# A decoder block on 8 Trainium2 cores: the conv gate's projection turned around and placed between the halves of the keys

## The chip, the cores and the metric

One Trainium2 chip, all 8 NeuronCores, one program on each. The time is device microseconds of the slowest core. Each core has a matrix engine (PE, whose loads of stationary operands the profile lists as PEld), VectorE (DVE), ScalarE (ACT), GpSimd (POOL) and a queue for transfers (SP). Three runs of the kernel before have a median of 335.85 us (335.51 to 337.12).

## What is computed

A hybrid decoder block for 512 tokens of width 1024, in float32:

```python
h = rms_norm(x, rms_mix_g)
q, k, v, g_ret, u_val, u_gate, gate_a, gate_b = np.split(h @ w_in, [256, 512, 1024, 1536, 2048, 2560, 3584])
a = (silu(g_ret) * group_norm(retention(rot(q), rot(k), v))) @ w_ret_proj
c = conv31(u_val * sigmoid(u_gate)) + dw_b          # causal, one filter of 31 taps per channel
b = silu(layer_norm(c)) @ w_conv_proj + b_conv_proj
x = x + (sigmoid(gate_a) * a + sigmoid(gate_b) * b) @ w_out
x = x + peer(rms_norm(x))                           # per token: 8 heads x 16 experts, from a table of 16384
out = rms_norm(x)
```

The expert part matches a query against two sets of 128 keys per head, takes the best 16 experts, gathers their rows of `peer_u` and `peer_v`, and weighs them.

## The kernel before

**Work split.** Each core makes 64 tokens of the output. For the retention and the convolution it needs tokens before its own, so it reads a window of 512 tokens (`xw`) of which the last 64 are its own. Nothing passes between cores.

**Order.** Each engine has its own program, written out by hand, and waits on semaphores. `JOBS` numbers PE's jobs in order; PE adds one to `pe_done` at each job's end, and others wait for a job's number (`done`). PSUM has 8 banks of 512 floats; jobs take them in a ring and a bank must have been freed (`start`). `LOADS` is the order of the weight loads: 34 loads of 1 MB each on SP's queue, each into a slot (`LOAD_SLOT`) of the on-chip memory, issued when the job that read the slot last is done. So SP issues loads in order, and one that waits holds back all behind it.

**First half, the mixers.** PE transposes the window of x (`XT`, four tiles of 128 tokens with two parts each; the last tile first) and VectorE copies it out as `xT`, with eight chunks of 128 channels. Then come, in PE's order: `Q` (query projection), `UV` (the conv's value), the other windows, `CS` (rotary tables), `UG` (the conv's gate), `K` (keys, two halves of 8 matmuls over all 512 tokens), `GR` and `GA` (retention gate and gate A), `SC` (scores, needs rotated keys `krot` and query `qz`), `G` (xr times the masked scores `scm`, the state seen through the retention), `CM` (channel mean of the convolution), `RO` (retention output), `GB` with `CV` (variance) and `YT` between its parts, `PA` and `PB` (projections of both branches), `WO`. `Q`, `UV` and `UG` have the weights as stationary side: for the gate 32 matmuls, four groups of channels by eight chunks, each with 96 token columns moving (the 64 own tokens and the taps before them). The result stands with channels on partitions, as the convolution wants it.

**VectorE's order.** Copies of `xT`; `conv_in("UG")` scales the gate by each token's inverse root mean square (`rrow`); ScalarE takes the sigmoid in place (`sg`); VectorE multiplies value and gate into `cpad`. Then 31 taps of 4 instructions each (`tap`), in a fixed order with other work: taps 0 to 2, the rotation of the query (`qraw`, `qtmp`, `qrot`, `qz`), taps 3 to 19, the masking of the scores (`scm`, four instructions, one per 128 tokens), taps 20 to 30, and the sums behind `CM`. PE's `G` waits for `scm`. GpSimd rotates the keys: for each half two products (`ktmp`), then `krot`.

**Second half, the experts.** PE computes the queries of four stages (`QT0` to `QT3`), matches them with the keys' table (`keyT`), VectorE ranks the scores and hands out expert numbers (`TI`), and GpSimd issues 62 gathers of 1 MB and 4 of half that, each into one of 8 slots of `rows`. For each gathered tile VectorE takes the dot products with the token's row that PE has spread (`BC`), ScalarE the GELU, and PE adds the weighted rows (`V`) and so frees the slot for the gather eight tiles on. The first gather can be issued when the first stage's ranking is done, behind the whole first half.

Of the kernel before, what the change touches and what calls it, by code (L numbers as in the profile page):

```python
# [30 lines left out]
TAPS = 31
CW = 96
# [18 lines left out]
ALU = mybir.AluOpType  # L51
ACT = mybir.ActivationFunctionType
# [27 lines left out]
ROWP_AT, N_ROWP = offsets(ROWP)  # L80


LOADS = [("Q", 0), ("UV", 0), ("UV", 1), ("UG", 0), ("UG", 1), ("K", 1)]
LOADS += [(job, part) for job, n in [("GR", 2), ("GA", 4)] for part in range(n)] + [("RO", 0), ("RO", 0)]
LOADS += [(job, part) for job, n in [("GB", 4), ("PA", 2)] for part in range(n)] + 2 * [("PB", 1)] + 4 * [("WO", 1)]
LOADS += [(f"QT{s}", part) for s in range(STAGES) for part in range(2)]
FIRST_LOAD = {}
# [3 lines left out]
LATE_SLOTS = 8  # L91
G_SLOTS = 8
Z_SLOTS = 8
WARM = (4, 9)
SINGLES = 4
BATCHES = [range(g, g + 2) for g in range(0, TILES - SINGLES, 2)] + [range(g, g + 1) for g in range(TILES - SINGLES, TILES)]


JOBS = [("XT", 2 * WT - 2), ("XT", 2 * WT - 1), ("Q", 0), ("RB", 0), ("UV", 0), ("UV", 1)]
JOBS += [("XT", i) for i in range(2 * WT - 2)] + [("CS", 0), ("CS", 1)] + [("UG", 0), ("UG", 1), ("K", 0), ("K", 1), ("GR", 0), ("GR", 1)]  # L100
JOBS += [("GA", i) for i in range(4)] + [("SC", 0), ("SC", 1)] + [("G", i) for i in range(4)] + [("CM", 0), ("RO", 0)]
JOBS += [("GB", 0), ("CV", 0), ("GB", 1), ("GB", 2), ("YT", 0), ("GB", 3)]
JOBS += [("PA", 0), ("PA", 1), ("PB", 0), ("PB", 1), ("MT", 0), ("MT", 1), ("WO", 0), ("WO", 1)]
JOBS += [("HT", 0), ("HT", 1), ("QT0", 0), ("QT0", 1), ("FX", 0), ("FX", 1), ("FS", 0), ("FS", 1), ("MS", 0)]
# [20 lines left out]

SLOT_KB = [64 + 8 * w for w in range(W_SLOTS)] + [16, 24, 32, 0]
SLOT_OPEN = {10: ("GR", 0), 11: ("GR", 0), 12: ("SC", 1), 13: ("G", 3)}
LOAD_SLOT = [0, 1, 2, 3, 4, 5, 6, 7, 8, 9, 0, 1, 2, 3, 4, 5, 10, 11, 8, 9, 0, 1, 6, 7, 12, 13, 2, 3, 4, 5, 0, 1, 6, 7]
LOAD_AFTER, LOAD_NTH = [], []
for _i, _w in enumerate(LOAD_SLOT):  # L130
    _same = [i for i in range(_i) if LOAD_SLOT[i] == _w]
# [36 lines left out]
def build(nc, xw, weights, table, keys, consts, params, rowp, rope, out):  # L168
# [3 lines left out]
    def at(name, shape, kb, dt=F32):  # L172
        return nc.alloc_sbuf_tensor_at(name, shape, dt, offset=base + int(kb * KB))
# [4 lines left out]
    xT = at("xT", [P, DC, SEQ], 16)  # L178
# [37 lines left out]
    def more(name, shape, dt=F32):  # L216
        n = 4
        for s in shape[1:]:
            n *= s
        t = at(name, shape, top[0], dt)  # L220
        top[0] += (n + 31) // 32 * 32 / KB
        return t
# [3 lines left out]
    picked = at("picked", [P, TOPK, NCAND], top[0], BF16)  # L226
    equal = at("equal", [P, RANKS, CAND_8], top[0])
    val = more("val", [P, CH, CW])
    sg = more("sg", [P, CH, CW])
    cpad = more("cpad", [P, CH, CW])  # L230
    qraw = more("qraw", [P, 2, T])
    qrot = more("qrot", [P, 2, T])
# [2 lines left out]
    cacc = more("cacc", [P, CH, T])  # L235
# [26 lines left out]
    rrow = more("rrow", [P, P])  # L262
# [6 lines left out]
    ssq, r2, rst3 = small[:, 0:4], small[:, 4:8], small[:, 8:9]  # L269
# [31 lines left out]
    def sem(name):  # L301
        return ctx.enter_context(nc.semaphore(name))
# [12 lines left out]
    sq_done, rt3_done, kraw_done, sg_done, hs_done = (sem(n) for n in ("sq_done", "rt3_done", "kraw_done", "sg_done", "hs_done"))  # L315
# [2 lines left out]
    qrow_done, qT_done, sc_done, exp_done, gelu_done = (sem(n) for n in ("qrow_done", "qT_done", "sc_done", "exp_done", "gelu_done"))  # L318
    sqf_done, rtf_done, fin_act = sem("sqf_done"), sem("rtf_done"), sem("fin_act")

    warm_in, ones_in, qraw_done, val_done, ug_done = (sem(n) for n in ("warm_in", "ones_in", "qraw_done", "val_done", "ug_done"))
    xT_done, r2_done, diag_done, rb_done, hT_done, qz_done, conv_done, scm_done = (sem(n) for n in ("xT_done", "r2_done", "diag_done", "rb_done", "hT_done", "qz_done", "conv_done", "scm_done"))
    cc_done, cvar_done, gvar_done, cn_done, yrow_done, mix_done = (sem(n) for n in ("cc_done", "cvar_done", "gvar_done", "cn_done", "yrow_done", "mix_done"))
    x1_done, hnT_done, rst1_done, hn_done, lo_done, exp_in, spread_done = (sem(n) for n in ("x1_done", "hnT_done", "rst1_done", "hn_done", "lo_done", "exp_in", "spread_done"))
# [61 lines left out]
    def _(pe):  # L386
        def start(job):

            for b, uses in zip(BANK[job], USES[job]):
                if uses:  # L390
                    pe.wait_ge(bank_free[b], uses)
            return bank(job)

        def end(mm):
            mm.then_inc(pe_done, 1)

        def weights_in(load):
            pe.wait_ge(w_in[LOAD_SLOT[load]], 16 * LOAD_NTH[load])

        def columns(job, parts, rhs, n):  # L400

            b = start((job, 0))
            for part in range(parts):
                load = FIRST_LOAD[job] + part
                if job == "Q":
                    pe.wait_ge(q_left_in, 16)
                else:
                    weights_in(load)
                for j in range(2):
                    if job == "Q" and j == 1:  # L410
                        weights_in(load)
                    t = 2 * part + j
                    w = w_slot(load, 2)[:, j, :].rearrange("p (c m) -> p c m", c=DC)
                    for c in range(DC):
                        mm = pe.matmul(b[:, t * n:(t + 1) * n], w[:, c, :], rhs[:, c, :], start=(c == 0), stop=(c == DC - 1))  # L415
                end(mm)

        def project_part(job, lhs, chunks, parts, n, part):

            b = start((job, 0)) if part == 0 else bank((job, 0))  # L420
            load, per = FIRST_LOAD[job] + part, chunks // parts
            weights_in(load)
            w = w_slot(load, per)
            for q in range(per):
                c = part * per + q
                for half in range(2):
                    mm = pe.matmul(b[half * T:(half + 1) * T, 0:n], lhs(c), w[:, q, half * n:(half + 1) * n],  # L427
                                   start=(c == 0), stop=(c == chunks - 1))
            end(mm)
# [55 lines left out]
        for w in range(2):  # L485
            b = start(("CS", w))
            end(pe.matmul(b, thin_rope[:, 2 * SEQ:], thin_rope[:, w * SEQ:(w + 1) * SEQ], start=True, stop=True))
        columns("UG", 2, xT[:, :, SEQ - CW:], CW)

        load = FIRST_LOAD["K"]  # L490
        weights_in(load)
        pe.wait_ge(xT_done, 2 * WT)
        for j in range(2):
            b = start(("K", j))
            w = w_slot(load, 2)[:, j, :].rearrange("p (c m) -> p c m", c=DC)
            for c in range(DC):
                mm = pe.matmul(b, w[:, c, :], xT[:, c, :], start=(c == 0), stop=(c == DC - 1))  # L497
            end(mm)
        def own(c):
            return hT[:, c, T:]  # L500

# [29 lines left out]
        def channel_sum(job, src):  # L531
            b = start((job, 0))
            end(pe.matmul(b[:, 0:2 * P], mean512[:, :], wide(src[:, :, :]), start=True, stop=True))

        pe.wait_ge(pair_done, 3)
        pe.wait_ge(conv_done, TAPS * CH)
        channel_sum("CM", cacc)

        b = start(("RO", 0))
        pe.wait_ge(hs_done, DC)  # L540
        for part in range(2):
# [158 lines left out]
    def _(act):  # L700
        def copy_out(job, dst, func=ACT.Copy, n=512):
            done(act, job)
            return act.activation(dst, bank(job)[:, 0:n], func)  # L703

        def free(job, copied, count=1):

            act.wait_ge(copied, count)
            act.sem_inc(freed(job), 1)
# [16 lines left out]
        for w in range(2):  # L725
            copy_out(("CS", w), cs[:, w, :]).then_inc(cs_done, 1)
            free(("CS", w), cs_done, w + 1)
        act.wait_ge(ug_done, 1)
        act.activation(wide(sg[:, :, :]), wide(sg[:, :, :]), ACT.Sigmoid).then_inc(sg_done, 1)
        for j in range(2):  # L730
            copy_out(("K", j), kraw[:, j, :]).then_inc(kraw_done, 1)
            free(("K", j), kraw_done, j + 1)
        copy_out(("GR", 1), wide(gs[:, :, :]), ACT.Silu, n=2 * P).then_inc(gs_done, 1)
        free(("GR", 0), gs_done)
        copy_out(("GA", 3), sa[:, :], ACT.Sigmoid).then_inc(sa_done, 1)
# [140 lines left out]
    def _(dve):  # L876
# [51 lines left out]
        for part in range(2):  # L928
            dve.tensor_tensor(hT[:, 4 * part:4 * part + 4, :], xT[:, 4 * part:4 * part + 4, SEQ - P:], bc(rrow[:, :], 1, 4), ALU.mult).then_inc(hT_done, 1)

        def conv_in(job, dst, signal):
            done(dve, (job, 1))
            dve.tensor_tensor(dst[:, :, :], bank((job, 0))[:, 0:CH * CW].rearrange("p (c n) -> p c n", c=CH), bc(rrow[:, P - CW:], 1, CH), ALU.mult).then_inc(signal, 1)
            free((job, 0), signal, 1)

        conv_in("UV", val, val_done)
        for tt in range(WT - 1):
            window(tt)
        conv_in("UG", sg, ug_done)
        dve.wait_ge(sq_done, WT)  # L940
        inverse_square(slice(0, WT - 1))

# [4 lines left out]
        dve.tensor_tensor(cmask[:, :, :], bc(rd[:, WT - 1, :], 2, T), bc(C("causal"), 1, H), ALU.mult).then_inc(cmask_done, 1)  # L947

        dve.wait_ge(val_done, 1)
        dve.wait_ge(sg_done, 1)  # L950
        after(dve.tensor_tensor(wide(cpad[:, :, :]), wide(val[:, :, :]), wide(sg[:, :, :]), ALU.mult))

        def tap(k):
            for ch in range(CH):
# [49 lines left out]
        m = []  # L1004
# [339 lines left out]
```

## Time and profile before

| | |
|---|---|
| median of 3 runs | 335.85 us (335.51 to 337.12) |
| the profiled execution, its time | 336.85 us |
| its spans, by core | 333.1 to 335.0 us |
| core 0 (the slowest): PE busy | 263.5 us, 79% |
| VectorE, ScalarE, GpSimd busy | 182.9, 56.2, 75.3 us |
| transfers of core 0 | 106.89 MB, mean 319 GB/s |
| of these gathers, by GpSimd's queue | 67.11 MB |
| of these weights and inputs, by SP's queue | 39.10 MB |

The times in the profile count from the first instruction of a core. The profiled execution's own time is longer than its span by what lies ahead of the first and behind the last instruction. A float32 matmul appears as two records (a transpose as one).

### The profile page before, as it was taken

The numbers are of one execution on the slowest core, as the hardware profiler recorded it, in microseconds if no ns is written. First come the engines' busy times: TensorE is split into PE (matmuls) and PEld (weight loads), VectorE is DVE, ScalarE is ACT, GpSimd is POOL, SyncE is SP. The second block draws the span as 40 slices with busy tenths as digits, with TensorE's granted clock in tenths as the row PEclk, the third lists the DMA queues.
The fourth block names the chain that finished last, engine by engine and source line by source line (L and its number), as shares of the span: only waits on it lengthen the run. The fifth ranks groups of instructions, "written<-read, shape, count | busy, mean of one in ns | idle before, by whom it ended". The sixth has DMA issues, their size and how long they took to land.

```text
span 335.0 us, 4603 instructions; the slowest of 8 cores (333.1 to 335.0 us)
## 1 busy us (share of the span) xinstructions
PE 263.5 (79%) x1604; PEld 126.2 (38%) x1604; DVE 182.9 (55%) x694; ACT 56.2 (17%) x113; POOL 75.3 (22%) x98
## 2 busy tenths in 40 slices
PE   8999999999999974858695697496976476676682
PEld 7898443885355542213232232121421121121120
DVE  2231999953222583796536874688533434434453
ACT  4142122123500242220004000030000000000003
POOL 2000053000210071241222244222234223322400
PEclk9999999999999998795879789967598987776878
DMA  7999999999999999999999999999999999999981
GB/s 175 314 330 331 328 335 328 322 335 324 343 332 332 335 341 329 334 315 340 317 335 339 338 336 329 329 330 348 319 316 337 338 331 321 346 335 330 338 282 44
DMA packets 16066, 106.89 MB, mean 319 GB/s; under 512 B 1798, under 2 KB 2310, under 8 KB 3756
## 3 DMA queue, kind: packets, MB, share of 16 engines
q0 software_dynamic: 9504, 67.11, 59.9%
q1 hardware_dynamic: 6252, 39.10, 35.7%
q10 hardware_dynamic: 288, 0.39, 0.4%
q8 instruction: 13, 0.21, 0.2%
q14 instruction: 9, 0.07, 0.1%
HBM read 106.33 MB, written 0.26 MB: 318 GB/s over the span
## 4 chain that ended last, share of the span: by engine, by line
DMA 44%; PE 37%; DVE 10%; issue 3%; SPq 2%; POOL 2%; ACT 1%; POOLq 0%; DVEq 0%; ACTq 0%
DMA rows<-table,idx 34%; PE psum L427 10%; PE psum L653 6%; DMA wslot<-weights 5%; DVE rows L1195 5%; DMA rows<-table,last_idx 5%; PE psum L523 4%; PE psum L497 4%; PE psum L442 3%; PE psum L644 3%; PE psum L415 2%; DVE picked L1140 2%; POOL rows L862 1%; PE psum L548 1%; PE psum L512 1%
## 5 line engine op out<-in xcount | busy, mean ns | idle before, releaser
L1195 DVE SCALAR_TENSOR_TENSOR rows<-rows,psum 128x1024 f32<-128x1024 f32 x64 | 78.1, 1221 | 68.7 <-DMA rows<-table,idx 63.8
L644 PE MATMUL psum<-hsplit,sel 64*128 64x512 f32 x256 | 53.3, 507 | 55.7 <-DVEq L890 55.4
L862 POOL DMA_INDIRECT rows<-table,idx x62 | 58.7, 946 | 152.3 <-PE psum L653 121.0
L653 PE MATMUL psum<-rows,wide_w 128*32 128x512 f32 x512 | 82.6, 773 | 1.7 <-DMA rows<-table,last_idx 1.7
L644 PEld LDWEIGHTS psum<-hsplit,sel 64*128 64x128 f32 x256 | 23.3, 219 | 98.5 <-DVEq L890 89.0
L804 ACT ACTIVATE ge<-dots 128x2 f32<-128x2 f32 (+1 forms) x34 | 6.9, 203 | 161.6 <-DVE rows L1195 161.5
L653 PEld LDWEIGHTS psum<-rows,wide_w 128*32 128x32 f32 x512 | 15.5, 129 | 45.1 <-issue 35.0
L960 DVE SCALAR_TENSOR_TENSOR cacc<-cpad,prm,cacc 128x64 f32<-128x64 f32 x120 | 30.2, 328 | 0.1
L415 PE MATMUL psum<-xT,wslot 128*128 128x96 f32 (+1 forms) x160 | 18.5, 276 | 1.0 <-DMA wslot<-weights 1.0
L415 PEld LDWEIGHTS psum<-xT,wslot 128*128 128x128 f32 x160 | 18.1, 192 | 2.1 <-issue 1.4
L427 PE MATMUL psum<-wslot,hT 128*64 128x512 f32 (+1 forms) x96 | 18.0, 524 | 0.0
L427 PE MATMUL psum<-wslot,hnT 128*64 128x256 f32 x128 | 15.5, 393 | 0.1
L1208 DVE TENSOR_TENSOR wide_w<-ge,gm 128x16 f32<-128x16 f32 (+1 forms) x34 | 6.4, 187 | 16.5 <-ACT ge L804 16.1
L845 POOL TENSOR_TENSOR ktmp<-kraw,cs 128x512 f32<-128x512 f32 x4 | 5.3, 1353 | 42.9 <-ACT kraw L703 42.9
L523 PE MATMUL psum<-scm,xr 128*128 128x256 f32 x64 | 14.0, 379 | 0.0
L497 PE MATMUL psum<-xT,wslot 128*128 128x512 f32 x32 | 13.9, 593 | 0.0
L523 PEld LDWEIGHTS psum<-scm,xr 128*128 128x128 f32 x64 | 12.2, 190 | 1.7
L427 PEld LDWEIGHTS psum<-wslot,hnT 128*64 128x64 f32 x128 | 8.9, 142 | 7.5 <-issue 3.2
L855 POOL CAST sel<-pair 128x64 fp32r<-128x64 f32 x16 | 2.9, 238 | 36.5 <-issue 36.5
L1140 DVE SCALAR_TENSOR_TENSOR picked<-cst,pf,cande 128x54 bf16<-128x54 f32 (+1 forms) x56 | 10.7, 255 | 0.0
L427 PEld LDWEIGHTS psum<-wslot,hT 128*64 128x64 f32 x96 | 6.7, 137 | 9.2 <-issue 8.1
L497 PEld LDWEIGHTS psum<-xT,wslot 128*128 128x128 f32 x32 | 6.0, 190 | 7.2 <-issue 7.2
(186 smaller groups left out, 224.9 us busy)
## 6 DMA issues: line engine op xcount, KB each, us to landing
wslot<-weights SPq DMA_DIRECT2D x33, 1024.0 KB, 23.7
xr<-xw SPq DMA_DIRECT2D x3, 512.0 KB, 15.4
wslot<-weights SPq DMA_DIRECT2D x2, 512.0 KB, 8.2
keyT<-keys SPq DMA_DIRECT2D x1, 1024.0 KB, 15.4
rows<-table,idx POOLq DMA_INDIRECT x62, 18.4
xr<-xw ACTq DMA_DIRECT2D x1, 256.0 KB, 3.5
xr<-xw SPq DMA_DIRECT2D x1, 256.0 KB, 3.4
cst<-consts SPq DMA_DIRECT2D x1, 173.0 KB, 15.5
```

The source lines that it names most:

```text
L415: mm = pe.matmul(b[:, t * n:(t + 1) * n], w[:, c, :], rhs[:, c, :], start=(c == 0), stop=(c == DC - 1))
L427: mm = pe.matmul(b[half * T:(half + 1) * T, 0:n], lhs(c), w[:, q, half * n:(half + 1) * n], start=(c == 0), stop=(c == chunks - 1))
L442: mm = pe.matmul(b[half * T:(half + 1) * T, 0:2 * P], lhs(c), w[:, half * HD + piece * 2 * P:half * HD + (piece + 1) * 2 * P], start=(fres ...
L497: mm = pe.matmul(b, w[:, c, :], xT[:, c, :], start=(c == 0), stop=(c == DC - 1))
L523: mm = pe.matmul(b[:, j * H * T:(j + 1) * H * T], xr[:, mt, c * P:(c + 1) * P], scm[:, mt, :], start=(mt == 0), stop=(mt == WT - 1))
L644: mm = pe.matmul(psum[:, BANK["BC", g][half], :], sel[tok, g % NT, :], hsplit[tok, part, :], start=(part == 0), stop=(part == 1))
L653: mm = pe.matmul(psum[q * 32:(q + 1) * 32, ACC, :], wide_w[:, g % Z_SLOTS, th, NT - 1 - n:NT - 1 - n + T // 2], rows[:, slot, 1, half * HD ...
L804: act.activation(ge[:, batch.start:batch.stop], dots[:, batch.start:batch.stop], ACT.Gelu).then_inc(gelu_done, 1)
L862: pool.indirect_dma_start(rows[:, g % G_SLOTS, :, :].rearrange("p a d -> p (a d)"), None, table, bass.IndirectOffsetOnAxis(idx[:, g // SNT ...
L960: ins = dve.scalar_tensor_tensor(cacc[:, ch, :], src, PR("dww", ch * TAPS + k), cacc[:, ch, :], ALU.mult, ALU.add)
L1140: n_k = step(dve.scalar_tensor_tensor(picked[:, k, 0:n], C("iota")[:, 0:n], pf[:, s, k:k + 1], cande[:, s, 0:n], ALU.is_equal, ALU.mult, a ...
L1195: dve.scalar_tensor_tensor(u, u, 1.0, psum[:, b:b + 2, :].rearrange("p b d -> p (b d)"), ALU.mult, ALU.mult, accum_out=dots[:, g:g + 1]).t ...
```

## The change

The keys' weights (one load) are moved ahead of the gate's two. PE's order becomes: first half of `K`, the gate, then three of eight chunks of `K`'s second half, four transposes of the gate (`GT`), and the other five chunks. The gate's projection now has `xT`'s last 128 tokens as stationary side and the weights moving, 512 channels wide: 8 matmuls, with tokens on partitions. As the tokens are on partitions, ScalarE does scale and sigmoid in one instruction out of PSUM, with `rst3` as the scale per partition; PE transposes the result back; VectorE multiplies it out of PSUM with the value. `conv_in("UG")` on VectorE is gone. The gate's weights are laid out by chunks (`chunks(u_gate, 4)`), `sg` becomes 128 x 512 and gets a place of its own. The slots of three later loads change places: the loads behind the gate's and the keys' slots still wait for these jobs, and the second half of `QT0` waits for a part of `GB` rather than for `RO`. `CM` moves from ahead of `RO` to behind it. The ring of banks shifts for all jobs in between.

```diff
-LOADS = [("Q", 0), ("UV", 0), ("UV", 1), ("UG", 0), ("UG", 1), ("K", 1)]
+LOADS = [("Q", 0), ("UV", 0), ("UV", 1), ("K", 1), ("UG", 0), ("UG", 1)]
+GATE_AT = 3
-JOBS += ... [("UG", 0), ("UG", 1), ("K", 0), ("K", 1), ("GR", 0), ("GR", 1)]
+JOBS += ... [("K", 0), ("UG", 0), ("UG", 1), ("GT", 0), ("K", 1), ("GR", 0), ("GR", 1)]
-JOBS += ... [("G", i) for i in range(4)] + [("CM", 0), ("RO", 0)]
+JOBS += ... [("G", i) for i in range(4)] + [("RO", 0), ("CM", 0)]
-LOAD_SLOT = [0, 1, 2, 3, 4, 5, 6, 7, 8, 9, 0, 1, 2, 3, 4, 5, 10, ...]
+LOAD_SLOT = [0, 1, 2, 3, 4, 5, 6, 7, 8, 9, 0, 1, 2, 4, 5, 3, 10, ...]
+    sg = at("sg", [P, CH * P], 56)
-    sg = more("sg", [P, CH, CW])
@@ tensor engine
-        columns("UG", 2, xT[:, :, SEQ - CW:], CW)
-
-        load = FIRST_LOAD["K"]
-        weights_in(load)
+        def key_half(j, chunks):
+            w = w_slot(FIRST_LOAD["K"], 2)[:, j, :].rearrange("p (c m) -> p c m", c=DC)
+            for c in chunks:
+                mm = pe.matmul(bank(("K", j)), w[:, c, :], xT[:, c, :], start=(c == 0), stop=(c == DC - 1))
+            return mm
+
+        weights_in(FIRST_LOAD["K"])
         pe.wait_ge(xT_done, 2 * WT)
-        for j in range(2):
-            b = start(("K", j))
-            w = w_slot(load, 2)[:, j, :].rearrange("p (c m) -> p c m", c=DC)
-            for c in range(DC):
-                mm = pe.matmul(b, w[:, c, :], xT[:, c, :], start=(c == 0), stop=(c == DC - 1))
+        start(("K", 0))
+        end(key_half(0, range(DC)))
+
+        b = start(("UG", 0))
+        for part in range(2):
+            load = FIRST_LOAD["UG"] + part
+            weights_in(load)
+            w = w_slot(load, HC)
+            for q in range(HC):
+                c = part * HC + q
+                mm = pe.matmul(b, xT[:, c, SEQ - P:], w[:, q, :], start=(c == 0), stop=(c == DC - 1))
             end(mm)
+
+        start(("K", 1))
+        key_half(1, range(GATE_AT))
+        pe.wait_ge(sg_done, 1)
+        transposes(("GT", 0), sg)
+        end(key_half(1, range(GATE_AT, DC)))
...
-        pe.wait_ge(pair_done, 3)
-        pe.wait_ge(conv_done, TAPS * CH)
-        channel_sum("CM", cacc)
         b = start(("RO", 0))
...
+        pe.wait_ge(pair_done, 3)
+        pe.wait_ge(conv_done, TAPS * CH)
+        channel_sum("CM", cacc)
         project_part("GB", own, DC, 4, HD, 0)
@@ scalar engine
-        act.wait_ge(ug_done, 1)
-        act.activation(wide(sg[:, :, :]), wide(sg[:, :, :]), ACT.Sigmoid).then_inc(sg_done, 1)
         for j in range(2):
             copy_out(("K", j), kraw[:, j, :]).then_inc(kraw_done, 1)
             free(("K", j), kraw_done, j + 1)
+            if j == 0:
+                done(act, ("UG", 1))
+                act.activation(sg[:, :], bank(("UG", 0)), ACT.Sigmoid, scale=rst3).then_inc(sg_done, 1)
+                free(("UG", 0), sg_done)
@@ vector engine
-        conv_in("UG", sg, ug_done)
...
         dve.wait_ge(val_done, 1)
-        dve.wait_ge(sg_done, 1)
-        after(dve.tensor_tensor(wide(cpad[:, :, :]), wide(val[:, :, :]), wide(sg[:, :, :]), ALU.mult))
+        done(dve, ("GT", 0))
+        dve.tensor_tensor(cpad[:, :, :], val[:, :, :], bank(("GT", 0)).rearrange("p (c n) -> p c n", c=CH)[:, :, P - CW:], ALU.mult).then_inc(cpad_done, 1)
+        free(("GT", 0), cpad_done, 1)
```

## Rows read from the trace of the kernel before

**Rows 1.** Windows of core 0: stretch, length, busy (instructions), granted clock, DMA share, GB/s.
```profile
0.00:10.00 10.00, 8.75 (x40) 7.46 (x40) 2.41 (x8) 5.17 (x7) 1.97 (x10) 1.00 0.82 196
10.00:117.00 107.00, 103.79 (x669) 68.04 (x667) 56.58 (x209) 25.01 (x43) 11.33 (x23) 1.00 0.99 330
```

**Rows 2.** First gather's issue in GpSimd's timeline, on cores 0, 3 and 4.
```profile
116.61 1.13 POOL L862 DMA_INDIRECT rows<-table,idx  x1 [23.62 <-DVE idx L1160]
...
120.44 1.14 POOL L862 DMA_INDIRECT rows<-table,idx  x1 [23.63 <-DVE idx L1160]
...
121.54 1.13 POOL L862 DMA_INDIRECT rows<-table,idx  x1 [23.64 <-DVE idx L1160]
```

**Rows 3.** Spans and mean granted clock by core.
```profile
core 0: 335.0 us, clock 0.884
...
core 3: 333.1 us, clock 0.884
core 4: 333.8 us, clock 0.884
```

**Rows 4.** Windows of core 4 around the start of its gathers.
```profile
120.00:122.00 2.00, 2.00 (x12) 0.79 (x8) 0.79 (x7) 0.38 (x1) 0.46 (x1) 1.00 0.70 266
122.00:124.00 2.00, 1.09 (x11) 0.83 (x10) 1.82 (x17) 0.98 (x2) 1.61 (x2) 0.89 0.88 205
```

**Rows 5.** The chain that ended last, core 0: start, length, what.
```profile
8.31 17.87 DMA wslot<-weights
...
26.32 7.36 PE psum L415 x64
33.67 13.76 PE psum L497 x32
...
61.55 13.81 PE psum L523 x64
75.37 0.43 PE psum L533 x2
...
76.34 3.71 PE psum L548 x64
```

**Rows 6.** VectorE's timeline, core 0: start, length, instruction, out and in, count.
```profile
22.05 4.88 DVE L902 TENSOR_TENSOR xT<-psum,prm 128x512 f32<-128x512 f32 x6
...
35.46 0.55 DVE L951 TENSOR_TENSOR cpad<-val,sg 128x384 f32<-128x384 f32 x1
36.04 0.98 DVE L957 TENSOR_SCALAR cacc<-cpad,prm 128x64 f32<-128x64 f32 x4
...
38.51 0.28 DVE L968 TENSOR_TENSOR qraw<-qraw,cst 128x128 f32<-128x128 f32 x1
...
40.56 19.81 DVE L960 SCALAR_TENSOR_TENSOR cacc<-cpad,prm,cacc 128x64 f32<-128x64 f32 x68
60.30 0.74 DVE L989 TENSOR_TENSOR scm<-psum,rd 128x256 f32<-128x256 f32 x2
...
62.49 8.71 DVE L960 SCALAR_TENSOR_TENSOR cacc<-cpad,prm,cacc 128x64 f32<-128x64 f32 x44
```

**Rows 7.** PE's timeline, core 0, the transposes of three windows.
```profile
21.15 2.78 PE L461 MATMUL psum<-cst,xr 128*128 128x128 f32 x24
```

**Rows 8.** Window of core 0 with GpSimd alone, in the taps 3 to 19.
```profile
41.00:54.00 13.00, 8.03 (x6) 1.00 0.99 334
```

**Rows 9.** ScalarE's timeline, core 0, the gate's sigmoid.
```profile
34.30 0.52 ACT L729 ACTIVATE sg<-sg 128x384 f32<-128x384 f32 x1 [6.44 <-DVE sg L933]
```

**Rows 10.** Window of core 0 after the first gathers.
```profile
130.00:135.00 5.00, 2.20 (x16) 1.01 (x12) 2.11 (x8) 1.87 (x3) 0.00 (x0) 0.58 1.02 356
```

**Rows 11.** PE's timeline, core 0, in and around that window.
```profile
129.80 0.66 PE L620 MATMUL psum<-keyT,qT 128*64 128x128 f32 x8 [2.02 <-DVEq L890]
...
134.09 1.22 PE L644 MATMUL psum<-hsplit,sel 64*128 64x512 f32 x4 [2.80 <-DVEq L890]
```

**Rows 12.** PE's timeline, core 4, the gate's projection.
```profile
28.00 10.59 PE L415 MATMUL psum<-xT,wslot 128*128 128x96 f32 x64 [0.76 <-DMA wslot<-weights]
```

More of the change, by code:

```diff
@@ L99 @@
 JOBS = [("XT", 2 * WT - 2), ("XT", 2 * WT - 1), ("Q", 0), ("RB", 0), ("UV", 0), ("UV", 1)]
-JOBS += [("XT", i) for i in range(2 * WT - 2)] + [("CS", 0), ("CS", 1)] + [("UG", 0), ("UG", 1), ("K", 0), ("K", 1), ("GR", 0), ("GR", 1)]
-JOBS += [("GA", i) for i in range(4)] + [("SC", 0), ("SC", 1)] + [("G", i) for i in range(4)] + [("CM", 0), ("RO", 0)]
+JOBS += [("XT", i) for i in range(2 * WT - 2)] + [("CS", 0), ("CS", 1)] + [("K", 0), ("UG", 0), ("UG", 1), ("GT", 0), ("K", 1), ("GR", 0), ("GR", 1)]
+JOBS += [("GA", i) for i in range(4)] + [("SC", 0), ("SC", 1)] + [("G", i) for i in range(4)] + [("RO", 0), ("CM", 0)]
 JOBS += [("GB", 0), ("CV", 0), ("GB", 1), ("GB", 2), ("YT", 0), ("GB", 3)]
@@ L127 @@
 SLOT_OPEN = {10: ("GR", 0), 11: ("GR", 0), 12: ("SC", 1), 13: ("G", 3)}
-LOAD_SLOT = [0, 1, 2, 3, 4, 5, 6, 7, 8, 9, 0, 1, 2, 3, 4, 5, 10, 11, 8, 9, 0, 1, 6, 7, 12, 13, 2, 3, 4, 5, 0, 1, 6, 7]
+LOAD_SLOT = [0, 1, 2, 3, 4, 5, 6, 7, 8, 9, 0, 1, 2, 4, 5, 3, 10, 11, 8, 9, 0, 1, 6, 7, 12, 13, 2, 3, 4, 5, 0, 1, 6, 7]
 LOAD_AFTER, LOAD_NTH = [], []
@@ L319, in build @@
     sqf_done, rtf_done, fin_act = sem("sqf_done"), sem("rtf_done"), sem("fin_act")
-    warm_in, ones_in, qraw_done, val_done, ug_done = (sem(n) for n in ("warm_in", "ones_in", "qraw_done", "val_done", "ug_done"))
+    warm_in, ones_in, qraw_done, val_done, cpad_done = (sem(n) for n in ("warm_in", "ones_in", "qraw_done", "val_done", "cpad_done"))
     xT_done, r2_done, diag_done, rb_done, hT_done, qz_done, conv_done, scm_done = (sem(n) for n in ("xT_done", "r2_done", "diag_done", "rb_done", "hT_done", "qz_done", "conv_done", "scm_done"))
@@ L929, in _ @@
             dve.tensor_tensor(hT[:, 4 * part:4 * part + 4, :], xT[:, 4 * part:4 * part + 4, SEQ - P:], bc(rrow[:, :], 1, 4), ALU.mult).then_inc(hT_done, 1)
[L931 to L936, printed above, removed]
+        done(dve, ("UV", 1))
+        dve.tensor_tensor(val[:, :, :], bank(("UV", 0))[:, 0:CH * CW].rearrange("p (c n) -> p c n", c=CH), bc(rrow[:, P - CW:], 1, CH), ALU.mult).then_inc(val_done, 1)
+        free(("UV", 0), val_done, 1)
         for tt in range(WT - 1):
             window(tt)
-        conv_in("UG", sg, ug_done)
         dve.wait_ge(sq_done, WT)
@@ L1313 @@
     q, k, v, g_ret, u_val, u_gate, gate_a, gate_b = np.split(w_in, [256, 512, 1024, 1536, 2048, 2560, 3584], axis=1)
-    every = [pairs(halves(q)), pairs(u_val), pairs(u_gate), pairs(halves(k)), chunks(g_ret, 4), chunks(gate_a, 2), chunks(v, 4), chunks(gate_b, 2),
+    every = [pairs(halves(q)), pairs(u_val), pairs(halves(k)), chunks(u_gate, 4), chunks(g_ret, 4), chunks(gate_a, 2), chunks(v, 4), chunks(gate_b, 2),
              chunks(a["w_ret_proj"][0], 2), chunks(a["w_conv_proj"][0], 2), chunks(turns(a["w_out"][0]), 2)]
```

## The prediction

> **What bounds the kernel now.** I read the windows of the transfers first. Core 0's 16 DMA engines are busy 0.99 of the time from 10 to 117 us, at 330 GB/s, and 0.82 of it in the first 10 us [rows 1]. The first gather of expert rows goes out at 116.61 us on core 0 [rows 2], with weights still arriving. So there the amount of data sets the end, and the chain of arithmetic ahead of the first gather is hidden behind weight transfers. The question for this change is how much later that chain can be before it shows.
>
> The cores answer that among themselves. Core 3 issues its first gather at 120.44 us and core 4 at 121.54, four and five microseconds after core 0 [rows 2], yet their spans are 333.1 and 333.8 against 335.0 [rows 3]. From first gather to end core 0 takes 218.4 us, core 3 212.7, core 4 212.3. Core 4 has just reached the edge: its transfers fall to 266 and 205 GB/s around the start of its gathers [rows 4]; the weights are used up and the gathers' data is not there yet. I read this as: the span is about 334 as long as the first gather goes out by some 121.5 us, and its issue + 212.5 beyond that. An earlier gather is worth nothing; one later than core 4's costs its whole delay.
>
> Then the chain of waits ahead of the gather, on core 0. It runs unbroken on PE: the gate's projection (7.36 us for 64 records), the keys (13.76 for 32), and after two projections and the scores the gated state G from 61.55 to 75.37, CM, and the retention output RO at 76.34 [rows 5]. In VectorE's timeline the convolution starts at 36.04 with three taps, the query's rotation follows at 38.51, 17 taps of 4 instructions run from 40.56, and at 60.30 comes the first masking of scores (scm), for which PE's G waits [rows 6]. The scores are ready at about the same moment. So a second chain, gate, cpad, 20 taps with the rotation, scm, meets PE's with no slack at 60.3 us. That is what the change touches.
>
> **The change part by part, for core 0.**
>
> *The loads.* The keys' weights take the place of the gate's first ones, all loads are of one size, and those landed at 26.18 [rows 5]. But the keys need all four windows transposed, and VectorE finishes those at 22.05 + 4.88 = 26.93 [rows 6]. K's first half starts at 27.0, 0.7 us later than the gate did.
>
> *The gate's projection.* 64 records of 96 columns (7.36 us) become 8 matmuls of 512 columns, two records each. The keys' records of this shape take 13.76 / 32 = 0.43 us [rows 5]; the gate's 16 are 6.9 us. Gain on PE: 0.5. The product with the tokens as stationary side covers 128 tokens rather than 96, which eats nearly all of what fewer weight loads save.
>
> *The transposes.* Four, of the kind of which 24 take 2.78 us [rows 7]: 0.5 in all, and an estimated 0.1 at the waits. PE in all at the end of the keys: 0.7 − 0.5 + 0.6 = +0.8 us. Its bounds, 0.3 and 1.5, don't matter, because another term covers it.
>
> *When cpad can start.* K's first half ends at 27.0 + 6.9 = 33.9, the gate at 40.8. The sigmoid took 0.52 us for 384 columns [rows 9]; for 512, 0.6 is my estimate, so it is done at 41.5. PE meanwhile runs three chunks of K's second half, 6 records, to 43.4: the sigmoid is covered. The transposes end at 44.0, and cpad, one multiplication of 0.55 [rows 6], at 44.6. The first tap starts there instead of at 36.04: the convolution is 8.6 us late.
>
> *What this does to VectorE's queue.* Behind cpad stand taps 0 to 2 and the rotation (2.5 and 2.0 us, to 49.2), then 17 taps and only then scm. In those taps something is given back. 68 instructions took 19.81 us, 0.291 each, but the 44 of the last taps 8.71, 0.198 each [rows 6]; the difference is 6.3 us, and six GpSimd operations on the keys, three pairs, lie in that stretch [rows 8]. So a pair costs VectorE 2.1 us. The first pair now runs at about 35, while VectorE waits for the gate: 2.1 saved. 17 taps are then 17.7 us, to 66.9. The first scm is done at 67.3, and G starts there instead of at 61.55: **+5.8 us**. Bounds: 7.9 with nothing given back, 3.7 with two pairs given back. (The Trainium skill, "SBUF — State Buffer", section Who interferes with whom, says that only the port pair that VectorE and GpSimd share causes such stalls, as an exclusive lock. By a lock held for the pair's whole duration the saving would be its 8.03 / 3 = 2.7 us [rows 8] and the delay 5.2; the sum above goes by the 2.1 of the taps.)
>
> *PE idles.* The scores end at 61.55 + 0.8 = 62.35, so PE is empty for 5.0 us (the 0.8 is absorbed here). An idle PE has a price in this trace: among waits of 2.0 and 2.8 us [rows 11] the granted clock had a mean of 0.58 from 130 to 135 us, mostly the 1.2 GHz level [rows 10]. G is 13.8 us of dense matmuls right behind the new wait. On core 4 one early stretch at the lower level made the gate's 7.36 us into 10.59 [rows 12], a loss of 3.2. Here part of a low stretch can fall into the idle time itself, so the cost lies between 0 and 3.4 (the most of a stretch like core 4's, rounded up); I take +2.0. (The Trainium skill, "TensorE: Matmul & The Clock Gate", section HAM oscillation, has PE start its next burst at the lower clock after a wait between bursts; by that page the drop would be all but certain. The trace's drop around 130 us agrees.)
>
> *CM behind RO.* Before, CM's 0.43 us lay in the 0.97 between G's end and RO [rows 5], in which PE waits anyway for ScalarE to copy G out. Behind RO it has time of its own: +0.5. Its input, the convolution, ends at 67.3 + 1.3 + 8.7 = 77.3, before G does when G is late, so it doesn't wait.
>
> *To the first gather*: 5.8 + 2.0 + 0.5 = **+8.3 us**. The loads that SP issues behind these jobs are late by as much and the weight queue runs thin, but they still come in before the later gathers do, so this isn't counted twice. PSUM's banks shift by one in the ring; I find no bank that is asked for while its last reader is late, and cost it at nothing.
>
> *To the end.* The slowest core counts. Core 0: 116.6 + 8.3 + 212.5 = 337.4. A core that loses early, like core 4: 121.5 + 8.3 + 212.3 = 342.1. At least two of eight cores had such a loss [rows 2, 12], and PE's wait ahead of K is no shorter now, so I expect one again. A span of 342.1 stands against 335.0. The profiled execution took 336.85, 1.85 above its span, so it would take 343.9; the median, 335.85, lies 1.0 below that execution, so 342.9. For the chance that the late core is a milder one than core 4 I say **342.5 us**.
>
> **The rivals.**
> 1. *No clock drop in G.* The delay is 6.3 us, the slowest core 340.1, the time 340.9. For it: I have seen a drop only among several waits. Against: this wait is much longer than those.
> 2. *No core is late early on, and no drop.* Cores 0's like then set the end: 117 + 6.3 + 212.5 = 335.8, time 336.7, within what a measurement can tell from no change (0.5%, 1.7 us). For it: most cores start their gathers early. Against: the slowest of eight counts.
> 3. *Faster: a later gather mixes less with weights.* The two cores that gather latest have spans 1.2 and 1.9 us below core 0's. If it is the mixing of both kinds of transfer that costs core 0 this, a delay of up to 4.9 us (to core 4's start) brings it to 333.1, time 334.0. It decides only if the delay stays under 4.9 us on every core, late ones too; the sum says 6.3 at the least.
> 4. *Cold for longer.* All of G at the lower clock, up to 6.8 us instead of 2.0: time 347.
>
> **How the numbers follow.** The forecast 0.46, rival 1 0.30, rival 2 0.11, rival 3 0.05, rival 4 0.08. The range that leaves out no more than two in ten goes from 337.0 to 346.5: from rival 2's edge, through the bounds of 3.7 and 7.9 at scm and of 0 to 3.4 at the clock. Slower by over 0.5% (above 337.5) 0.84, within 0.11, faster 0.05.
>
> **What would show it.** First tap at 44 to 45 us; GpSimd's first pair of key products at about 35; PE idle for some 5 us ahead of G, released by scm; a granted clock under 1.00 in part of 62 to 76; first gathers at 123 to 130 us; the transfer rate falling ahead of the gathers' first data; first gather to end still 212 to 213 us. Wrong would be: G not waiting for scm, a rate of 330 GB/s throughout, or a time from first gather to end under 210 (then transfers alone don't set that stretch).

## Result and the profile after

The changed kernel is slower: ratio 1.0234, 95% interval 1.0182 to 1.0286. It took 343.57, 344.40, 345.16 and 345.92 us in the executions used here, where the kernel before had a median of 336.8; the median of all its timed runs, 349.72, isn't used, because it holds runs in which one die ran at a lower clock. The forecast was 342.5 us, +2.0%. The profiled execution took 345.16, with spans of 338.2 to 343.3 us; core 4 is the slowest.

The first rows to compare are those of VectorE on core 0 (start, length, instruction), with [rows 6]:

```profile
22.50 4.88 DVE L920 TENSOR_TENSOR xT<-psum,prm 128x512 f32<-128x512 f32 x6
...
44.59 0.56 DVE L965 TENSOR_TENSOR cpad<-val,psum 128x384 f32<-128x384 f32 x1 [15.94 <-PE psum L451]
45.30 0.98 DVE L972 TENSOR_SCALAR cacc<-cpad,prm 128x64 f32<-128x64 f32 x4 [0.15 <-DVE cpad L965]
...
49.83 17.51 DVE L975 SCALAR_TENSOR_TENSOR cacc<-cpad,prm,cacc 128x64 f32<-128x64 f32 x68
67.26 1.32 DVE L1004 TENSOR_TENSOR scm<-psum,rd 128x256 f32<-128x256 f32 x3
```

VectorE sits idle for 15.94 us until the transposed gate is there. The first tap starts at 45.30 instead of 36.04, 9.3 us later, and the masks at 67.26 instead of 60.30, 7.0 later. The 68 instructions of the 17 taps take 17.51 us and not 19.81: GpSimd's first pair of products now runs at 35.38, ahead of them:

```profile
35.38 2.49 POOL L863 TENSOR_TENSOR ktmp<-kraw,cs 128x512 f32<-128x512 f32 x2 [32.74 <-ACT kraw L719]
```

PE's timeline on core 0, with [rows 5]:

```profile
27.48 7.12 PE L492 MATMUL psum<-xT,wslot 128*128 128x512 f32 x16 [0.56 <-DMA wslot<-weights]
34.44 7.03 PE L507 MATMUL psum<-wslot,xT 128*128 128x512 f32 x16
41.30 2.74 PE L492 MATMUL psum<-xT,wslot 128*128 128x512 f32 x6
43.88 0.60 PE L451 MATMUL psum<-cst,sg 128*128 128x128 f32 x4
...
59.17 3.72 PE L529 MATMUL psum<-qz,krot 128*128 128x256 f32 x16
67.82 15.74 PE L540 MATMUL psum<-scm,xr 128*128 128x256 f32 x64 [4.93 <-DVE scm L1004]
84.53 3.71 PE L561 MATMUL psum<-wslot,hs 128*64 128x128 f32 x64 [0.97 <-issue]
88.18 0.70 PE L550 MATMUL psum<-cacc,mean 128*128 128x256 f32 x2
88.81 1.94 PE L428 MATMUL psum<-wslot,hT 128*64 128x512 f32 x8
```

Here is the new wait: 4.93 us ahead of G, released by scm, the same on all eight cores to 0.02 us. Behind it G takes 15.74 us. The same 64 records took 13.98 in the kernel before, with no wait ahead of them:

```profile
61.39 13.98 PE L523 MATMUL psum<-scm,xr 128*128 128x256 f32 x64
```

RO begins 0.97 behind G as it did, and CM (L550) stands bare behind RO.

The granted clock in the wait and in G, from the windows of core 0 (stretch, length, busy by engine, clock, DMA share, GB/s):

```profile
64.00:67.00 3.00, 0.00 (x0) 0.00 (x0) 3.00 (x17) 0.00 (x0) 0.00 (x0) 1.00 0.99 341
69.00:71.00 2.00, 2.00 (x7) 1.55 (x6) 1.95 (x10) 0.00 (x0) 0.00 (x0) 0.50 0.99 336
72.00:76.00 4.00, 4.00 (x20) 3.54 (x19) 4.00 (x22) 0.84 (x2) 0.00 (x0) 1.00 1.00 336
```

While PE is idle the clock still reads 1.00. In the first part of G it is 0.50, the 1.2 GHz level, and from 72 us on it is 1.00 again.

First gathers of the eight cores, from GpSimd's timelines, go out at 125.68 to 128.98 us; before, at 116.61 to 121.54 [rows 2]. Three of those rows (cores 0, 3, 4) and the spans, with [rows 2, 3]:

```profile
125.68 1.13 POOL L880 DMA_INDIRECT rows<-table,idx  x1 [23.64 <-DVE idx L1175]
...
128.98 1.13 POOL L880 DMA_INDIRECT rows<-table,idx  x1 [23.63 <-DVE idx L1175]
...
128.60 1.14 POOL L880 DMA_INDIRECT rows<-table,idx  x1 [23.62 <-DVE idx L1175]
```

```profile
core 0: 338.4 us, clock 0.909
...
core 3: 341.9 us, clock 0.895
core 4: 343.3 us, clock 0.825
```

From first gather to end these are 212.7, 212.9 and 214.7 us. And the transfers are no longer solid. Windows of core 4, with [rows 1, 4]:

```profile
10.00:117.00 107.00, 99.15 (x549) 61.40 (x547) 47.86 (x175) 22.24 (x37) 10.74 (x22) 0.95 0.95 310
...
100.00:105.00 5.00, 5.00 (x28) 1.87 (x26) 0.69 (x1) 1.06 (x2) 2.91 (x16) 1.00 0.26 82
...
128.00:132.00 4.00, 3.14 (x15) 1.37 (x15) 3.46 (x29) 1.72 (x5) 2.79 (x3) 0.84 0.66 190
```

The first dip (82 GB/s) is SP's queue: it issues the table of keys at 103.69, once the late jobs have freed their slots, and by then nearly all it had issued has landed. The second is the one ahead of the gathers' data. Both are places where the chain was hidden and now isn't.

### The profile page after: what moved, and what is told of

Same layout as the page of the kernel before. It is cut to its first block, busy times and chain, and to the rows that moved or that the text cites. A ratio compares the mean times of both kernels' runs of the same rounds, so it can differ in the third digit from the quotient of the medians.

```text
span 343.3 us, 4516 instructions; the slowest of 8 cores (338.2 to 343.3 us)
## 1 busy us (share of the span) xinstructions
PE 280.1 (82%) x1560; PEld 127.5 (37%) x1560; DVE 180.1 (52%) x693; ACT 56.4 (16%) x113; POOL 75.3 (22%) x98
## 4 chain that ended last, share of the span: by engine, by line
PE 42%; DMA 33%; DVE 18%; issue 4%; ACT 2%; POOL 1%; POOLq 0%; DVEq 0%; ACTq 0%
DMA rows<-table,idx 28%; PE psum L428 8%; DVE cacc L975 6%; DVE rows L1210 5%; PE psum L669 5%; PE psum L540 5%; DMA rows<-table,last_idx 4%; PE psum L492 3%; PE psum L443 3%; PE psum L416 3%; PE psum L660 3%; PE psum L468 2%; PE psum L507 2%; DVE picked L1155 2%; PE psum L462 1%
## 5 line engine op out<-in xcount | busy, mean ns | idle before, releaser
L669 PE MATMUL psum<-rows,wide_w 128*32 128x512 f32 x512 | 88.9, 827 | 2.1 <-DMA rows<-table,last_idx 1.9
L660 PE MATMUL psum<-hsplit,sel 64*128 64x512 f32 x256 | 55.2, 521 | 42.8 <-DVEq L908 40.0
L975 DVE SCALAR_TENSOR_TENSOR cacc<-cpad,prm,cacc 128x64 f32<-128x64 f32 x120 | 27.9, 311 | 0.1
L540 PE MATMUL psum<-scm,xr 128*128 128x256 f32 x64 | 16.9, 434 | 4.9 <-DVE scm L1004 4.9
L540 PEld LDWEIGHTS psum<-scm,xr 128*128 128x128 f32 x64 | 14.1, 222 | 7.8 <-issue 5.3
L492 PE MATMUL psum<-xT,wslot 128*128 128x512 f32 x32 | 16.0, 653 | 1.2 <-issue 1.2
L428 PE MATMUL psum<-wslot,hnT 128*64 128x256 f32 x128 | 16.4, 412 | 0.1
L416 PEld LDWEIGHTS psum<-xT,wslot 128*128 128x128 f32 x96 | 11.0, 192 | 0.1
L416 PE MATMUL psum<-xT,wslot 128*128 128x96 f32 (+1 forms) x96 | 11.0, 274 | 0.0
L492 PEld LDWEIGHTS psum<-xT,wslot 128*128 128x128 f32 x32 | 6.5, 209 | 9.8 <-issue 9.8
```

Source lines behind the costliest of these rows:

```text
L492: mm = pe.matmul(bank(("K", j)), w[:, c, :], xT[:, c, :], start=(c == 0), stop=(c == DC - 1))
L540: mm = pe.matmul(b[:, j * H * T:(j + 1) * H * T], xr[:, mt, c * P:(c + 1) * P], scm[:, mt, :], start=(mt == 0), stop=(mt == WT - 1))
L660: mm = pe.matmul(psum[:, BANK["BC", g][half], :], sel[tok, g % NT, :], hsplit[tok, part, :], start=(part == 0), stop=(part == 1))
L669: mm = pe.matmul(psum[q * 32:(q + 1) * 32, ACC, :], wide_w[:, g % Z_SLOTS, th, NT - 1 - n:NT - 1 - n + T // 2], rows[:, slot, 1, half * HD ...
L975: ins = dve.scalar_tensor_tensor(cacc[:, ch, :], src, PR("dww", ch * TAPS + k), cacc[:, ch, :], ALU.mult, ALU.add)
```

## Experiments

My theory: the gate's place makes the convolution late; taps that stand ahead of the masks make the masks late; PE waits, falls to its lower clock, and the first gather, with it the end, moves out. Rivals: the turned form of the projection costs it; CM's place costs it; the loads' order costs it; the transfers cover all of it. Each ratio is to the kernel before timed on the same chip at the same time. The three groups below differed in chip or moment: the kernel before had medians of 341.05, 332.14 and 336.6 us. In the first group cores 4 to 7 took longer than cores 0 to 3, with the kernel before too (the last section shows the clock of one of them), and three of its four kernels have only medians, without an interval. So all four were run again in the third group, and the argument rests on that one.

### Fewer taps ahead of the masks

```diff
-        for k in range(3, 20):
+        for k in range(3, 12):
             tap(k)
...
-        for k in range(20, TAPS):
+        for k in range(12, TAPS):
```

> The changed kernel with one thing altered: VectorE masks the scores behind tap 11 rather than tap 19 (8 taps fewer ahead of scm, 8 more behind it; the gate's place, form and loads as in the change). Theory (the late masks make PE wait, and that delay reaches the first gather): the masks start at about 62 to 63 us, PE's wait of 4.9 us ahead of G falls under 1 us, G takes 14 us again, first gathers 6 to 7 us earlier than in the changed kernel (119 to 122), time 335 to 338, ratio to before 1.00. Rival (the order of loads, the shape of the projection or CM's place cost it): gathers stay at 125 or later and the time at 343 or more.

> The same kernel as masks_early (the changed kernel with the masks behind tap 11 rather than 19), for a chip on which the dies' cores differ less. Theory: no wait for scm ahead of G, G 14.0 us, first gathers 117.5 to 121, ratio to before 1.00 to 1.008. Rival (another part of the change costs it): ratio 1.02 or more.

First group: medians 343.38 against 341.05, 1.007; the time of 335 to 338 that I expected wasn't met there, as the kernel before was slower too. Third group: **1.0051 (1.0023 to 1.0078)**. PE's timeline on core 5 of the repeat:

```profile
61.43 3.72 PE L529 MATMUL psum<-qz,krot 128*128 128x256 f32 x16
64.98 13.98 PE L540 MATMUL psum<-scm,xr 128*128 128x256 f32 x64
79.94 3.71 PE L561 MATMUL psum<-wslot,hs 128*64 128x128 f32 x64 [0.98 <-issue]
```

No wait ahead of G, and G is at 13.98 again. First gathers at 118.88 to 122.77. The gate's place, its form, its loads and CM are all as in the change; eight taps moved by a line take back some four fifths of the loss (0.5% is left, where the change lost 2.3% in its own group). The rivals that lay the loss on another part alone are out. Of the 0.5% left (1.7 us), CM's place is 0.9 (below); the rest was not isolated.

### The turned gate ahead of both halves of the keys

```diff
-    [("K", 0), ("UG", 0), ("UG", 1), ("GT", 0), ("K", 1), ...]
+    [("UG", 0), ("UG", 1), ("GT", 0), ("K", 0), ("K", 1), ...]
...
-        start(("K", 0))
-        end(key_half(0, range(DC)))
         b = start(("UG", 0))
...
-        start(("K", 1))
-        key_half(1, range(GATE_AT))
+        weights_in(FIRST_LOAD["K"])
+        pe.wait_ge(xT_done, 2 * WT)
+        start(("K", 0))
+        key_half(0, range(GATE_AT))
         pe.wait_ge(sg_done, 1)
         transposes(("GT", 0), sg)
-        end(key_half(1, range(GATE_AT, DC)))
+        end(key_half(0, range(GATE_AT, DC)))
+        start(("K", 1))
+        end(key_half(1, range(DC)))
```

The loads are back in the order of before, and ScalarE takes the sigmoid ahead of both copies of the keys.

> The changed kernel with the gate in its turned form put ahead of both halves of the keys, loads in the order of before, the transposes behind three chunks of the keys' first half. Everything else as in the change (17 taps ahead of the masks, CM behind RO). Theory (place, not form): first tap at 37 to 38 us, masks at about 62, no wait worth naming ahead of G, first gathers at 117.5 to 122, time 335.5 to 338, ratio 1.00 to 1.005. Rival (the turned form with its transposes and the PSUM read costs it): first tap 40 us or later and a time of 340 or more.

> The same kernel as gate_first (the turned gate ahead of both halves of the keys). Theory: first tap at 37 to 38 us, no wait ahead of G, first gathers 117.5 to 121, ratio 1.00 to 1.008. Rival (the turned form itself costs it): ratio 1.015 or more.

First group: 342.71 against 341.05, 1.005. Third: **1.0043 (1.0007 to 1.0079)**. VectorE's timeline on core 1 and PE's on core 0:

```profile
38.19 0.98 DVE L970 TENSOR_SCALAR cacc<-cpad,prm 128x64 f32<-128x64 f32 x4
...
42.72 19.80 DVE L973 SCALAR_TENSOR_TENSOR cacc<-cpad,prm,cacc 128x64 f32<-128x64 f32 x68
62.45 1.31 DVE L1002 TENSOR_TENSOR scm<-psum,rd 128x256 f32<-128x256 f32 x3
```

```profile
26.47 7.38 PE L502 MATMUL psum<-wslot,xT 128*128 128x512 f32 x16
...
62.50 14.05 PE L539 MATMUL psum<-scm,xr 128*128 128x256 f32 x64 [0.35 <-DVE scm L1002]
```

With 17 taps ahead of the masks as in the change, but the gate early, the wait is 0.35 us. So the form is nearly free and the place is not: PE's time for the gate is 7.38 us where the old form took 7.36 [rows 5]. (This kernel moves the loads with the gate; that their order alone isn't the loss, the kernel with early masks has shown.) And the 68 tap instructions take 19.80 us again, because GpSimd's first pair falls on them again. That agrees with the term of 2.1 us (19.80 against 17.51: 2.3).

### The late masks alone, in the kernel before

```diff
-        for k in range(3, 20):
+        for k in range(3, 27):
             tap(k)
...
-        for k in range(20, TAPS):
+        for k in range(27, TAPS):
```

> The kernel before with one thing altered: the masks of the scores stand behind tap 26 rather than tap 19, so scm is 28 tap instructions (5.5 us) later, and nothing of the change is in it. Theory: PE waits 4.5 to 5 us ahead of G, the granted clock falls in G, first gathers 6.5 to 8 us later than before (124 to 129), ratio 1.015 to 1.025. Rival (the transfers cover such a delay, the loss of the change comes from elsewhere): ratio 1.00 to 1.005 in spite of later gathers.

> The same kernel as before_masks_late (the kernel before with the masks behind tap 26). Theory: PE waits 3.5 us or more ahead of G, first gathers 6 to 8 us later than before, ratio 1.012 to 1.025 where the cores of before gather at 121 us or earlier. Rival (scm's lateness isn't what the change lost): ratio under 1.008.

First group: ratio 1.0042 (0.9992 to 1.0091), which is what the rival expected. In its trace PE waits 3.5 us on cores 0 to 3, 2.7 and 2.8 on cores 4 and 5, but 0.46 and 0.59 us on cores 6 and 7, whose PE is late by itself; there is no trace of the kernel before from that group, so how much of the delay these cores had already is open. The repeat in the third group has the wait on all cores: **1.0174 (1.0149 to 1.0200)**. Core 0:

```profile
58.63 3.72 PE L512 MATMUL psum<-qz,krot 128*128 128x256 f32 x16
67.13 15.69 PE L523 MATMUL psum<-scm,xr 128*128 128x256 f32 x64 [4.78 <-DVE scm L989]
```

A kernel with nothing of the change in it shows the change's wait (4.8 us), its slow G (15.69; 15.6 to 16.9 by core) and three quarters of its loss.

### Keeping PE busy in the wait

```diff
+        for _ in range(5):
+            pe.matmul(psum[:, ACC, :], ident, wide(hT[:, 0:4, :]), start=True, stop=True)
         for q in range(4):
             b = start(("G", q))
```

> The changed kernel with five matmuls of 512 columns (4.3 us, result unused) in PE's wait between the scores and G, nothing else altered. Theory (idle PE falls to the lower clock): granted clock 1.00 through G, G takes 13.9 us rather than 15.7 to 17.1, first gathers 2 to 3 us earlier than in the changed kernel, time 2 to 3 us lower, 341 to 342.5. Rival (the fall of the clock has another cause, or is of no account to the end): G as long as before it and time unchanged at 344 to 345.

> The same kernel as filler (five unused matmuls in PE's wait ahead of G). Theory: G takes 14.0 us rather than 15.7 to 17.1, from G's start to the first gather 56.1 us rather than 57.9, ratio to before 0.005 to 0.009 below that of the changed kernel. Rival (the lower clock in G is of no account): ratio as the changed kernel's, 1.023 to 1.030.

First group: 347.98 against 341.05, 1.020, not the 341 to 342.5 that I expected. Third: 1.0199 (1.0160 to 1.0238). Core 3 of the repeat:

```profile
62.99 4.46 PE L534 MATMUL psum<-hT,cst 128*128 128x512 f32 x10
68.07 14.05 PE L543 MATMUL psum<-scm,xr 128*128 128x256 f32 x64 [0.63 <-DVE scm L1007]
```

G is back at 14.05 on all eight cores, and from G's start to the first gather it is 56.2 us on all eight, where the changed kernel has 57.8 to 59.2. So the slow G is the price of the idle PE, 1.7 to 3.1 us by core. In time the ratio is 0.0035 lower than the change's 1.0234, less than the 0.005 to 0.009 that I expected; the intervals overlap and the two were not timed together. So the traces show what the idle PE costs ahead of the first gather; that such a delay reaches the end is shown by the plain delay below, and not by these times. In the first group cores 4 to 7 ran late and there the five matmuls pushed G out (to 71.94 us with masks ready at 68.47 on core 6): filling a wait helps only a core that has the wait.

### CM back ahead of RO

```diff
+        pe.wait_ge(pair_done, 3)
+        pe.wait_ge(conv_done, TAPS * CH)
+        channel_sum("CM", cacc)
         b = start(("RO", 0))
...
-        pe.wait_ge(pair_done, 3)
-        pe.wait_ge(conv_done, TAPS * CH)
-        channel_sum("CM", cacc)
         project_part("GB", own, DC, 4, HD, 0)
```

> The changed kernel with CM put back ahead of RO, nothing else altered. Theory: CM's 0.4 us is hidden again while PE waits for ScalarE's copy of G, first gathers 0.5 to 0.9 us earlier after G's start than in the changed kernel, time lower by 0.5 to 0.9 us, hardly measurable. Rival (CM's place is what costs): time lower by 3 us or more.

1.0287 (1.0260 to 1.0315), beside the unaltered change's 1.0302 in the same group: 0.5 us, no difference that the times can tell. The traces can: on core 3, G of 17.01 and of 16.93 us, G's start to first gather 58.2 with CM back and 59.1 with it behind RO. CM's place costs 0.9 us, not the loss.

### Both kernels again, and a plain delay

> The kernel before, unaltered, to have its trace beside those of the other runs on one chip. Theory: each core's span is about its first gather + 211 to 213 us where that gather is issued at 121 us or later, and not below 333 to 334 where it is earlier. Rival (the span has nothing to do with the first gather): no such line through the eight cores.

> The changed kernel, unaltered, for comparison on one chip. Theory: first tap at 44.5 us or later, PE waits for scm ahead of G for up to 5 us (less on a core whose PE is late by itself), first gather + 211 to 213 gives each core's span, ratio 1.015 to 1.025. Rival (the loss was of one chip): ratio under 1.01.

The third kernel is the one before with idle work ahead of the experts' first query:

```diff
             transposes(("HT", part), x1[:, part * 2 * P:(part + 1) * 2 * P])
+        for _ in range(9):
+            pe.matmul(psum[:, ACC, :], ident, x1[:, :], start=True, stop=True)
```

> The kernel before with nine matmuls of 512 columns (7.7 us, result unused) ahead of the first expert query: the chain to the first gather is late by a known amount with no wait and no lower clock in it, and nothing of the change. Theory: first gathers 7.7 us later, DMA rate falling ahead of the gathers' data, each span = first gather + 211 to 213, ratio 1.012 to 1.022. Rival (weights in hand cover such a delay): ratio under 1.005.

| second group | ratio | first gathers, us | first gather to end, by core |
|---|---|---|---|
| before again | 1.001 (0.9992 to 1.0029) | 116.06 to 118.52 | 210.5 to 213.2 |
| the change again | 1.0302 (1.0276 to 1.0328) | 125.92 to 128.86 | 208.7 to 211.8 |
| before, 7.5 us late | 1.0216 (1.0186 to 1.0246) | 123.83 to 126.19 | 209.4 to 211.9 |

The added matmuls run back to back at full speed (18 records in 7.89 us on core 4), and G's start to the first gather goes from 55.2 to 62.7 us on every core. 7.5 us of delay cost 7.2 us of time (2.16% of 332.14). Windows of core 0 show where, as the weights end and the gathers' data isn't there:

```profile
95.00:100.00 5.00, 4.27 (x36) 2.54 (x38) 1.27 (x3) 0.77 (x2) 0.00 (x0) 1.00 1.00 336
117.00:124.00 7.00, 6.33 (x55) 3.99 (x52) 4.12 (x25) 2.20 (x4) 0.00 (x0) 1.00 0.42 150
124.00:128.00 4.00, 3.09 (x14) 1.20 (x13) 3.57 (x30) 1.88 (x4) 3.00 (x3) 0.83 0.13 33
```

In this group the transfers were faster (one window of core 6 of the kernel before):

```profile
10.00:117.00 107.00, 104.15 (x669) 68.19 (x668) 56.76 (x210) 25.14 (x44) 11.66 (x23) 1.00 1.00 339
```

339 GB/s against 330 [rows 1]. My reading is that faster transfers use the weights up sooner, so that the same chain has less cover: core 0 here issues at 116.06 and ends 211.5 later, where on the first chip it had 218.4. It is argued from two groups of runs, and no run altered the transfer rate.

The change costs 3.0% here and 2.3% there, and less cover is the smaller part of that. By the mean of the eight cores, the first gather moved from 118.51 to 127.27 us (+8.8) on the first chip and the span grew by 6.8; here it moved from 116.96 to 127.64 (+10.7) and the span grew by 9.9. Of the 3.1 us more in span, 1.9 are a larger delay: here G takes 16.7 to 17.1 us on every core (there 15.65 to 17.11), and five cores lose 1.6 to 1.7 us in the keys' first half (there two).

## Why the prediction was right, and where it was not

- **The chain to the masks.** Predicted: first tap 44.6, 17 taps in 17.7, G at +5.8. Measured on core 0: 45.30, 17.51, and G from 61.39 to 67.82, +6.4. What was short: the keys started at 27.48 and not at 27.0, because the windows' copies began at 22.50 instead of 22.05, and cpad to first tap takes 0.71 rather than 0.55. The GpSimd term was near in size (2.1, measured 2.3), and gate_first shows it coming back when the gate is early.
- **The wait.** Predicted 5.0 us, measured 4.91 to 4.93 on all cores: both chains start at K, so K's later start moved both. The kernel before with late masks has nearly the same wait, 4.8.
- **The clock.** Predicted +2.0, between 0 and 3.4. Measured +1.7 to +3.1 by core; filler takes it away. So rival 1 (no drop) is wrong on every core. The bound of 3.4 was looser than its rows, which give 3.2. The +2.0 was a choice between the bounds, and so was its being near.
- **CM.** Predicted +0.5, measured +0.9: between RO's start and GB's start there are 4.28 us where there were 3.52, and the rest of the 0.9 comes behind that. This term was the one most mis-sized; I counted the record and not what the detour adds around it.
- **To the first gather.** Predicted +8.3 on core 0; measured 125.68 − 116.61 = +9.1, of which 6.4, 1.8 and 0.9.
- **The turned form.** Predicted a gain of 0.5 less 0.6 for the transposes, about nothing. Measured: the gate took 7.03 us instead of 7.36, a gain of 0.3, and the transposes 0.60. gate_first's ratio of 1.004 (0.2 to 2.7 us by its interval) with CM's 0.9 us in it leaves little for the form.
- **From there to the end.** "Issue + 212.5" is a middle and not a constant: 212.3 to 214.8 in the changed kernel, 208.7 to 213.2 in the second group, 211.2 to 217.1 in the third. In the second group six cores of three kernels were under 210 (208.7 at the least), which I had named as a sign that transfers alone don't set that stretch. Transfers ran faster there (338 GB/s from 117 to 315 us on core 4 of the kernel before, where the first chip had 332 on core 0 from 135 to 315), and by that ratio 212.5 becomes an estimated 208.7, so the sign doesn't decide. What failed is the edge, "about 334 as long as the first gather goes out by some 121.5": it was read off one execution. In the second group no core shows such a flat stretch: 7.5 us of delay cost 7.2, so the edge lies no later than about where the cores already stood (116 to 118, an estimate).
- **The late core.** Predicted: one core loses 3.2 us early, slowest first gather 129.8, span 342.1. Measured: cores 4 and 5 took 8.80 and 8.56 us for the first half of the keys instead of 7.11, a loss of 1.7 at most, and on core 3, with the slowest first gather (128.98), the keys started 2.4 us late. The slowest span, 343.3, comes from 214.7 us behind a gather at 128.60, on core 4, whose mean clock was 0.825; why this stretch took 2.4 us longer than 212.3 there wasn't isolated. An early loss that was too large hid half of that miss. Core 4's row:

```profile
27.52 8.80 PE L492 MATMUL psum<-xT,wslot 128*128 128x512 f32 x16 [1.19 <-issue]
```

- **The time.** Forecast 342.5, measured 344.8 (the middle of the four executions), 2.3 us more. The span's miss is 1.2 of it; the rest is the step from span to median (0.85 allowed, 1.5 measured) and the 0.4 that I took off for a milder core.
- **The weights.** I said that the queue would run thin without being counted twice. It ran nearly dry (82 GB/s from 100 to 105 us on core 4). Whether that cost anything by itself was not isolated: from first gather to end the cores took 212.3 to 214.8 us, against the 212.5 assumed.
- **The rivals.** Rival 2 (no late core, no drop) and rival 4 (all of G at the lower clock, 6.8 us) are out: first gathers spread over 3.3 us, and no G lost more than 3.1. Rival 3 (later gathers mix less and gain) finds nothing: with early masks and with the gate first the mean first gather is 1.7 and 1.1 us later than in the first trace of the kernel before (118.51), and both are 0.4 to 0.5% slower.

No altered kernel was faster than the kernel before.

## What to carry to other kernels

Moving a cheap operation costs what stands behind its consumer in that engine's order: here a first tap 9.3 us late had 20 taps in front of the one result that PE waited for. When a producer is moved later, move the urgent item in the consumer's queue forward with it. And before trusting that a delay is hidden under transfers, find when the covering transfers end on every core, and in more than one execution: that point lay at about 121 us in one group of runs here and no later than 118 in another.

## What the runs showed of the hardware

A wait of 4.9 us on PE costs more than itself: the 64 records behind it take 15.7 to 17.1 us rather than 13.98. The granted clock on core 0 of the changed kernel read 1.00 during the wait, 0.50 (the 1.2 GHz level) from 69 to 71 us in G and 1.00 again from 72 us, and with five matmuls in the wait it stayed at 1.00 throughout. (The Trainium skill, "TensorE: Matmul & The Clock Gate", section HAM oscillation: a burst behind such a wait starts cold. All eight cores of the changed kernel agree.)

I had not expected a fall of the clock without any wait, which the traces of the first group show. On core 7 of the first group's before_masks_late PE was busy all the time and the clock stayed at 0.81 (columns: stretch, length, PE busy, clock, DMA share, GB/s); the keys' 32 records took 15.91 us there, 13.93 on core 0 of the kernel before:

```profile
42.00:46.00 4.00, 4.00 (x9) 0.81 1.00 342
46.00:50.00 4.00, 4.00 (x9) 0.81 1.01 358
50.00:54.00 4.00, 4.00 (x23) 0.81 1.03 344
```

On cores 4 and 5 of the same die the clock was 1.00 from 42 to 46 us. (The Trainium skill, "TensorE: Matmul & The Clock Gate", section Seeing it yourself, tells of a peak-current limit that takes the clock of a whole die to 13/16. 13/16 is 0.81, which agrees with the rows' value; that two cores of the die stood at 1.00 beside them does not agree. No run here was made to test it.)

Last, six GpSimd operations cost VectorE's taps an estimated 6.3 us (0.291 against 0.198 us for each of 68 instructions, [rows 6]); with two of them moved into VectorE's idle time, 2.3 us came back.
